# Attention: the row of negated maxima moved by four transfers, the output's sums and its scaling at two places

### What is the reference?

```python
def attend(q_nope, q_pe, k_nope, k_pe, v):
    ...
        s = jnp.einsum('bqhd,bkhd->bhqk', qn_b, k_nope) + jnp.einsum('bqhr,bkr->bhqk', qp_b, k_pe)
        p = jax.nn.softmax(s.astype(jnp.float32) * scale, axis=-1).astype(v.dtype)
        return jnp.einsum('bhqk,bkhd->bqhd', p, v)
```

### What was edited?

The row of negated maxima no longer passes through TensorE and ScalarE: SyncE issues four transfers for each group, each of which takes one column of `neg_max` (128 partitions, one float each) to 128 neighbouring floats of one partition under the rounded queries. VectorE's work on a finished group is cut in two: both sums stay at place 6, and the reciprocal and the scaling move to place 3 of the next group. Some waits follow from that.

```diff
-        NEG_ROW, COPY_ROW = NS - AHEAD + 1, NS - AHEAD + 2
...
-                dve.wait_ge(row_done, group_done(j, g - 1))
+                if behind(j, g - 1):
+                    dve.wait_ge(row_loaded, 64 * (j * G + g))
                 nc.vector.tensor_reduce(nm[:], mx[:], AX.X, ALU.max, negate=True).then_inc(nm_done, 1)
...
-            for i in range(TG):
-                last = nc.tensor.matmul(kv_ps[0:1, i * P:(i + 1) * P], nm[:, i:i + 1], ident_r[:],
-                                        start=True, stop=True)
-            last.then_inc(row_done, 1)
-
-        def act_row(act, j, g):
-            act.wait_ge(row_done, group_done(j, g))
-            nc.scalar.copy(qhi[g % QRING][QK:QK + 1, :], kv_ps[0:1, :]).then_inc(row_copied, 1)
+        def rows_ready(eng, j, g):
+
+            eng.wait_ge(row_loaded, 64 * (j * G + g + 1))
...
             load_mod(0, 0)
+
+            def row(j, g):
+
+                sp.wait_ge(nm_done, j * G + g + 1)
+                for i in range(TG):
+                    sync.dma_start(qhi[g % QRING][QK:QK + 1, i * P:(i + 1) * P].bitcast(F32),
+                                   nm[:, i:i + 1].bitcast(F32),
+                                   allow_slow_non_contiguous=True).then_inc(row_loaded, 16)
+
+            row(0, 0)
...
                             load_mod(j, g - 1)
+                            row(j, g - 1)
...
                     if n == 0:
                         pe.wait_ge(q_split, j * G + g + 1)
-                        pe.wait_ge(row_copied, group_done(j, g))
+                        rows_ready(pe, j, g)
...
-                    if n == NEG_ROW and within(j, g + 1, G):
...
-                        pe_row(pe, j, g + 1, (j + 1) * UNITS + issued)
                     if n == MOD_STEP:
                         pe.wait_ge(mod_loaded, (j * G + (g + 1)) * 16)
-                        pe.wait_ge(o_done, group_done(j, g - 2) if behind(j, g - 1) else 1)
+                        if behind(j, g - 2):
+                            pe.wait_ge(halved, j * G + g - 1)
...
-                    if n == COPY_ROW and within(j, g + 1, G):
-                        act_row(act, j, g + 1)
...
-            def out_scaled(j, g):
+            def out_reduced(j, g):
                 dve.wait_ge(ot_done, group_done(j, g))
+                if behind(j, g - 1):
+                    dve.wait_ge(o_done, j * G + g)
                 nc.vector.reduce_sum(total[:], kv_ps[:].rearrange("p (t k) -> p t k", t=TG), AX.X).then_inc(totals, 1)
                 nc.vector.reduce_sum(halves[:], OT_ps[:].rearrange("p (t b d) -> p t d b", t=TG, b=2), AX.X)\
                     .then_inc(halved, 1)
+
+            def out_scaled(j, g):
+
                 dve.wait_ge(totals, j * G + g + 1)
                 nc.vector.reciprocal(rinv[:], total[:]).then_inc(inv_done, 1)
...
                     if n == O_STEP and behind(j, g - 1):
-                        out_scaled(j, g - 1)
+                        out_reduced(j, g - 1)
+                    if n == MOD_STEP and behind(j, g - 2):
+                        out_scaled(j, g - 2)
...
             add_to_sums(H // 2 - 1, S - 1)
+            out_scaled(H // 2 - 1, G - 2)
+            out_reduced(H // 2 - 1, G - 1)
             out_scaled(H // 2 - 1, G - 1)
```

More of the change, by code:

```diff
@@ L1168, in attention @@
         mx, nm = sb("chunk_max", [P, TG, NC]), sb("neg_max", [P, TG], F32R)
-        ident_r = sb("ident_r", [P, P], F32R)
         OTs, rinv = t["kpeT"][:, 0:CH], sb("row_inv", [P, TG])
@@ L1185, in attention @@
         a_done, max_done, nm_done = sem("a_chunk"), sem("a_chunk_max"), sem("a_neg_max")
-        row_done, row_copied = sem("a_row_done"), sem("a_row_copied")
+        row_loaded = sem("a_row_loaded")
         q_hi_done, q_split = sem("a_q_hi"), sem("a_q_split")
@@ L1395, in _ @@
                 pe.sem_inc(ring, PRIMED)
-            for once in (row_done, ot_done):
+            for once in (ot_done,):
                 pe.sem_inc(once, 1)
@@ L1404, in _ @@
                     pe_unit(pe, FIRST_V[s], 0, first_ps[FIRST_V[s] % 4][:], 3)
-            pe.wait_ge(constants, 2)
-            pe_row(pe, 0, 0, UNITS)
             pe.wait_ge(k_ropes, 2)
@@ L1438, in body @@
                         pe_unit(pe, UNIT_STEP[head_step], j + 1, kv_ps[:], 0)
-                    if n == NEG_ROW and within(j, g + 1, G):
-                        issued = sum(at_step <= head_step for at_step in UNIT_STEP) if hl == 1 and within(j, 1, 1) else 0
-                        if behind(j, g - 1):
-                            pe.wait_ge(totals, j * G + g)
-                        pe_row(pe, j, g + 1, (j + 1) * UNITS + issued)
                     if n == MOD_STEP:
                         pe.wait_ge(mod_loaded, (j * G + (g + 1)) * 16)
-                        pe.wait_ge(o_done, group_done(j, g - 2) if behind(j, g - 1) else 1)
+                        if behind(j, g - 2):
+                            pe.wait_ge(halved, j * G + g - 1)
                         for k in range(DK):
@@ L1454, in body @@
                         pe.wait_ge(mod_added, j * G + g + 1)
+                        issued = sum(at_step < head_step for at_step in UNIT_STEP) if hl == 1 and within(j, 1, 1) else 0
+                        pe.wait_ge(unit_split, 1 + (j + 1) * UNITS + issued)
                         out_transposed(j, g - 1)
@@ L1472, in out_transposed @@
                 pe.wait_ge(sums_copied, group_done(j, g))
-                pe.wait_ge(row_copied, group_done(j, g + 1 if within(j, g + 1, G) else g))
+                if behind(j, g - 1):
+                    pe.wait_ge(totals, j * G + g)
                 for i in range(TG):
@@ L1477, in out_transposed @@
                 pe.wait_ge(o_copied, group_done(j, g))
-                pe.wait_ge(o_done, group_done(j, g - 1))
+                if behind(j, g - 1):
+                    pe.wait_ge(halved, j * G + g)
                 for i in range(TG):
@@ L1492, in _ @@
                 act.sem_inc(ring, PRIMED)
-            for once in (row_copied, o_copied, sums_copied):
+            for once in (o_copied, sums_copied):
                 act.sem_inc(once, 1)
@@ L1501, in _ @@
             act_q(act, 0, 1)
-            act_row(act, 0, 0)
             act.wait_ge(k_rests, 2)
@@ L1545, in _ @@
                 dve.sem_inc(ring, PRIMED)
-            for once in (unit_split, o_done):
-                dve.sem_inc(once, 1)
+            dve.sem_inc(unit_split, 1)
             nc.vector.memset(ones[:], 1.0).then_inc(constants, 1)
-            nc.vector.tensor_copy(ident_r[:], t["ident"][:]).then_inc(constants, 1)
             for u in range(NC):
```

### What does the profiler show before the change?

How to read it: one execution, slowest core, us unless ns; L and a number is a source line. 1 busy time by engine, 2 the same in 40 slices (tenths; PEclk the granted TensorE clock), 3 DMA queues, 4 the chain that set the end, 5 groups by cost and what they waited for, 6 DMA issues and landing times. The chain is left out here.

```text
span 2742.2 us, 45501 instructions
## 1 busy us (share of the span) xinstructions
PE 2476.2 (90%) x13398; PEld 2068.5 (75%) x13399; DVE 1845.0 (67%) x3288; ACT 1504.4 (55%) x2736; POOL 1285.3 (47%) x1193
## 2 busy tenths in 40 slices
PE   8999788999999999999999799962699999999990
PEld 4999675777877777778777588852498998989880
DVE  3444464888888878888888434448666767667653
ACT  3444324778888877888877522220154555545433
POOL 1333203887798778878988433331012221222214
PEclk9999898999999999999999899975599999999995
DMA  7222221000000000000000333340277878778747
GB/s 232 67 73 72 78 61 32 22 22 22 24 22 22 22 25 22 22 22 22 25 22 16 105 126 124 127 145 0 78 206 185 229 174 213 200 195 215 178 101 293
DMA packets 261716, 263.47 MB, mean 96 GB/s; under 512 B 23424, under 2 KB 223088, under 8 KB 261296
## 3 DMA queue, kind: packets, MB, share of 16 engines
q1 hardware_dynamic: 240992, 211.79, 25.5%
q0 software_dynamic: 10752, 38.05, 6.6%
q10 hardware_dynamic: 9808, 11.68, 1.2%
HBM read 200.86 MB, written 60.78 MB: 95 GB/s over the span
## 5 line engine op out<-in xcount | busy, mean ns | idle before, releaser
L129 POOL TENSOR_TENSOR probT_lo<-probT,probT_hi 128x512 fp32r<-128x512 f32 x640 | 816.0, 1289 | 178.1 <-ACT probT_hi L1526 141.1
L1312 DVE TENSOR_REDUCE chunk_max<-A_ps 128x1 f32<-128x512 f32 x640 | 436.6, 684 | 155.1 <-PE A_ps L1304 141.9
L1523 ACT ACTIVATE probT<-S_ps 128x512 f32<-128x512 f32 x640 | 381.4, 596 | 177.7 <-PE S_ps L1423 148.2
L1580 DVE TENSOR_TENSOR sum_ps<-sum_ps,probT 128x512 f32<-128x512 f32 x608 | 417.5, 687 | 10.6 <-ACT probT L1523 9.9
L1526 ACT CAST probT_hi<-probT 128x512 fp32r<-128x512 f32 x640 | 397.5, 621 | 20.4
L2285 POOL DMA_INDIRECT s_acc<-ys,idx x48 | 79.9, 1665 | 464.9 <-DVE ys L2418 400.7
L1304 PE MATMUL A_ps<-k_hi,q_hi 96*128 96x512 f32 x640 | 262.7, 412 | 21.6 <-DVE chunk_max L1312 20.7
L1466 PE MATMUL O_ps<-probT_hi,v_hi_lo 128*128 128x512 f32 x640 | 268.1, 419 | 1.7 <-ACT probT_hi L1526 1.7
L1468 PE MATMUL O_ps<-probT_lo,v_hi_lo 128*128 128x512 f32 x640 | 259.0, 405 | 6.4 <-POOL probT_lo L129 6.4
L1421 PE MATMUL S_ps<-q_hi,k_hi 97*128 97x512 f32 x640 | 261.3, 408 | 3.3 <-issue 2.1
L1422 PE MATMUL S_ps<-q_lo,k_hi 96*128 96x512 f32 x640 | 256.6, 401 | 0.0
(11 more groups left out here) (417 smaller groups left out, 5870.2 us busy)
## 6 DMA issues: line engine op xcount, KB each, us to landing
w_piece<-in_w_e_gate SPq DMA_DIRECT2D x64, 512.0 KB, 6.4
w_piece<-in_w_e_up SPq DMA_DIRECT2D x64, 512.0 KB, 7.2
w_piece<-in_w_e_down SPq DMA_DIRECT2D x64, 512.0 KB, 7.1
kpeT<-in_w_mod SPq DMA_DIRECT2D x32, 512.0 KB, 3.8
s_rows<-row SPq DMA_DIRECT2D x18, 520.0 KB, 3.0
s_acc<-kpeT SPq DMA_DIRECT2D x18, 512.0 KB, 2.6
z<-s_acc SPq DMA_DIRECT2D x18, 512.0 KB, 7.2
x_tile<-in_x_sample SPq DMA_DIRECT2D x16, 512.0 KB, 3.5
```

What stands on the lines that cost most here:

```text
L129: return eng.tensor_tensor(lo, src, hi.bitcast(F32), ALU.subtract)
L1312: nc.vector.reduce_max(mx[:, i, c:c + 1], A_ps[s % 2][:], AX.X).then_inc(max_done, 1)
L1523: nc.scalar.activation(prob[s % RING][:], S_ps[s % 2][:], ACT.Exp, scale=SCALE).then_inc(exp_done, 1)
L1580: ins = nc.vector.tensor_tensor(sum_ps[:], sum_ps[:], prob[s % RING][:], ALU.add)
```

### How fast was the old version?

| | |
|---|---|
| median of 3 runs | 2744.43 us (2743.33 to 2745.27) |
| profiled execution: its own time, span | 2744.07 us, 2742.2 us |
| PE, DVE, ACT, POOL busy over the span | 90%, 67%, 55%, 47% |
| attention (first to last group), about | 460 to 1540 us |
| granted TensorE clock, mean (share of full speed) | 0.939 |
| issue of one transfer on SyncE's queue during attention | 0.34 us |
| 64 KB and 16 KB from SBUF (`s_state<-normed`), issue to landing, median | 1.5 and 1.4 us |

### What did the forecast say?

It took TensorE to set the pace of attention, with VectorE nearly as full. Its terms, -30 - 7 + 3 = -34 us, gave 2710 us, 8 times in 10 between 2690 and 2742 us.

### What happened to the run time?

Change in run time: -0.79%.

| | before | after |
|---|---|---|
| median | 2743.88 us | 2722.07 us (2718.71 to 2724.32, 4 runs) |
| ratio, with its 95% interval | | 0.9921 [0.9904, 0.9938] |
| profiled span | 2742.2 us | 2720.8 us |
| start of the first score matmul | 466.6 us | 476.8 us |
| attention, from there to the end of the last scaling | 1076.6 us | 1042.8 us |

The kernel is 22 us faster: attention itself gained 33.8 us, and 10.2 us of that were lost again ahead of its first score and 2.2 us behind attention.

The account below looks back on a forecast made before the run.

Parts of the forecast that it names:

- VectorE's burst at place 6 overruns the two A_ps buffers: Attention: burst of 3.0 us against about 1.7 us covered, 1.3 us left over; about 30 of 39 us back.
- Each piece fits under 1.7 us: VectorE's burst cut into 1.4 us at place 6 and 1.6 us at place 3, each within two buffers' cover.
- The row's matmuls cost 7 us: Attention: the row's four matmuls delay TensorE by 0.24 us a group, 7 us over 31 groups.
- Only the first group loses, about 3 us: Start of attention: nothing covers the first row's transfers, so that group loses about 3 us.
- Four transfers take 3.2 us and fit into 6.4 us: Each group's row: four issues of 0.34 us plus landing, about 3.2 us, within 6.4 us from maximum to first scores.
- The feared way to 2830 us: Row some 2 us late every group, TensorE resumes at a lower clock, kernel 2830 us; slower was given 0.12.
- 37 for the two: Attention: gains forecast for split and row, about 30 us of TensorE's waits and 7 us of the row's matmuls.

Follow-up runs that it names:

- the split alone: Kernel before with only the sums at place 6 and the scaling at place 3, the row still by TensorE and ScalarE: 2727.7 us, ratio 0.9946.

### Why the prediction came near, and where its reasons were off

The main cause of the gain: VectorE's scaling of a finished group, which reads both its inputs from SBUF, waited about 1 us of its 1.4 to 1.5 us for GpSimd, inside a burst of work on whose end TensorE waited. Moved to place 3 of a group's 20 it falls into a pause of GpSimd's and takes 0.42 to 0.53 us in all groups but one, and TensorE's step at place 9, where it waited for the burst, falls from 2.15 to 1.38 us, 24.6 us over 32 groups. With the burst left whole but the wait for GpSimd taken away (the inverses kept in PSUM, the row by transfers in both), the kernel fell from 1.0009 to 0.9932 of the time before, and 18.2 of the 24.6 us at place 9 came back. The cut as such is worth the rest, about 6 us at that place; in the kernel's time it doesn't stand clear of the noise (with the inverses in PSUM, 0.9932 whole and 0.9923 cut).

- **TensorE waits in attention because VectorE's burst at place 6 overruns the two A_ps buffers of coarse scores: right, but 30 us was too much for it.** TensorE's wait for VectorE's maxima went from 39.2 to 8.0 us, much as expected. But the step that had waited shortened by 24.6 us only, and GpSimd took part of that back: with the split alone attention shortened by 20.3 us, and the kernel took 2727.7 us, a ratio of 0.9946.
- **Each piece fits under 1.7 us, so cutting is enough: this step failed.** The prediction carried the 1.4 to 1.5 us of the scaling over to its new place as if they were its work. Its work is 0.42 us; the rest depended on GpSimd. Put at place 16, the very same piece took up to 7.2 us, and the kernel 2854.8 us; with its inverses in PSUM there, 2726.2 us. A cut at the wrong place would have made the kernel 4% slower, and nothing in the prediction's sum would have told. Place 3 was taken because TensorE is busy there; that GpSimd pauses there was luck.
- **The row's matmuls cost 7 us: right in kind, too small.** With the row alone taken off TensorE and ScalarE, attention gained 12.0 us, 8.9 of them at the place of the matmuls.
- **Only the first group loses, about 3 us: mis-sized.** From its maxima to its scores it took 11.7 us in place of 3.4, and attention began 10.2 us later. (The other 1.9 us stem from ahead of the maxima, which came anywhere from 461.7 to 465.6 us in the traces here; what moves them stays open.) SyncE took its queue in order, and the first row stood behind a load that waits for GpSimd's remainders: issued 6.0 us after the maxima, it landed 11.5 us after them. With the row issued first, it came in 3.9 us, attention began 7.8 us earlier, and the kernel took 2713.0 us. The diff showed this order, and the prediction priced the latency alone.
- **Four transfers take 3.2 us and fit into 6.4 us: they fit, at 3.9 us as a median, with less to spare.** The four issues took 2.4 us together, 0.60 us each in place of the 0.34 taken over from a larger transfer. The 6.4 us were read from one group; before the change they were 4.7 to 7.1 us in the groups behind the first. In the groups between the first and the last, the row landed 0.36 to 3.8 us before the group's first score matmul: in some groups little was left. The feared way to 2830 us, the row late in every group, didn't come about: TensorE waited for it 9.4 us, at the first group.
- **Not foreseen: GpSimd takes 8.5 us back.** With VectorE out of the way TensorE reaches places 14 and 15 earlier, and waits there for GpSimd's remainders. All its waits of this kind made 29.8 us in place of 15.6.

By itself the split shortened attention by 20.3 us and the row by 12.0, together 32.3 of the 33.8 us measured; the prediction counted 37 for the two. The late start of 10.2 us and 2.2 us in the stages behind attention leave 21.4 us in the profiled executions. So the forecast of 2710 us was 12 us too low, 7 of them by the late first row. That attention itself came within 3 us is in part luck: the split was put 10 us too high, and the row 5 us too low.

The scaling with its inverses in PSUM took 0.42 us at place 6 and at place 16, beside a busy GpSimd. The Trainium skill's page "SBUF — State Buffer", section "Who interferes with whom", says that a VectorE instruction with two SBUF inputs contends with a GpSimd instruction that reads SBUF, and one with at most one SBUF input, outside the modes that use two ports, does not. The traces agree with that. The same page of the Trainium skill, section "Summary: rules for kernel authors", says of two such instructions that the second one to issue blocks until the first finishes. The traces differ on one point: at place 16 up to six of GpSimd's instructions ended, one behind the other, before the waiting scaling had its turn.

### What carries over to other kernels?

When an elementwise instruction lasts several times its work, look at what GpSimd does beside it before moving or cutting it: a VectorE instruction with both inputs in SBUF should stand where GpSimd pauses, or take one input from PSUM, which took four free columns here and no time clear of the noise (0.9923 against 0.9921). SyncE took its queue in order here, so a new transfer that something waits for belongs ahead of loads that wait themselves. And when a wait on one engine goes, see which engine is next in line: here GpSimd took back a third of what VectorE had released.

### What did the runs show of the hardware that was not expected?

- VectorE's scaling of 128x256 floats with two SBUF inputs ended 0.28 us after an instruction of GpSimd's whenever it had waited for one. Where GpSimd's next instruction came 0.08 to 0.12 us later, as before the change, the scaling was through after one (1.40 to 1.54 us in all). The gaps are GpSimd's own: with the inverses in PSUM, where VectorE doesn't wait, they are 0.09 to 0.12 us at place 6 too. Where GpSimd's instructions followed without a gap, the scaling at place 16 was passed by 4 to 6 of them and took 4.0 to 7.2 us. In 12 of these 21 cases GpSimd then stood idle; in 9 its next instruction followed at once, and what let VectorE in there stays open. With one input in PSUM the scaling took 0.42 us beside a busy GpSimd.
- VectorE's running sum, with one input in PSUM and one in SBUF, took 0.68 to 0.70 us throughout, beside the same GpSimd instructions.
- A transfer of 128 single floats from 128 partitions into one occupied SyncE's queue for 0.60 us as a median, and landed 2.0 us after its issue; one of 512 KB occupied it for 0.38 us. The view of the tile, kernel after (ns min/median/max), and the landing in us:

```profile
L1367 SPq DMA_DIRECT2D q_hi<-neg_max x128: 469/595/1882, 471.1 to 1484.1; - x128
...
DMA to landing us min/median/max: 1.9/2.0/3.7
```
